# One product per query broadcast, and values of the sample tokens in four column groups of TensorE, in a hybrid decoder step

## The diff under test

The two parts of a query are held in one tile, in rows 0 to 7 and 32 to 39 with zeroes between, and are broadcast by one product over 40 rows with two identity blocks one above the other. In `two_values` each of the four products of a call gets 32 columns of its own and accumulates with nothing; `two_out` copies the first halves out of bank 5 and adds the second halves to them. As every call now takes all of bank 5, it first waits for `two_out` of the call before it.

```diff
-        ident_r = misc("ident_r", [NB], F32R)
+        both_r = misc("both_r", [NB], F32R)
...
             def broadcast_query(n):
...
-                hi, lo = (qx_hi, qx_lo) if n < NB else (q_hi, q_lo)
-                row = ident_r[0:NB, b:b + 1].to_broadcast([NB, P])
-                pe.matmul(bank(4), row, hi[0:NB, :], start=True, stop=False)
-                pe.matmul(bank(4), row, lo[0:NB, :], start=False, stop=True).then_inc(bq_ps, 1)
+                parts = qx_parts if n < NB else q_parts
+                pe.matmul(bank(4), both_r[0:COLS + NB, b:b + 1].to_broadcast([COLS + NB, P]), parts[0:COLS + NB, :],
+                          start=True, stop=True).then_inc(bq_ps, 1)
...
             def two_values(kind, b, weight):
 
+                if b >= 2:
+                    pe.wait_ge(yg_sb, NB // 2 * kind + b // 2)
...
                 for j in range(2):
                     for s in (b, b + 1):
-                        at = COLS * (s % PER)
-                        mm = pe.matmul(bank(5)[at:at + COLS, :], weight[:, j, s, :], vals[:, s % 2, j, :], start=(j == 0),
-                                       stop=(j == 1))
+                        at = COLS * (2 * j + s % 2)
+                        mm = pe.matmul(bank(5)[at:at + COLS, :], weight[:, j, s, :], vals[:, s % 2, j, :], start=True,
+                                       stop=True)
...
             def point(p):
...
-                    if p >= 13:
-                        pe.wait_ge(yg_sb, p - 12)
                     two_values(0, 2 * (p - 11), pm_t)
...
-            link(dve.tensor_copy(ident_r[:, :], ident[:, 0:NB]))
+            link(dve.tensor_tensor(both_r[:, :], ident[:, 0:NB], ident[:, COLS:COLS + NB], ALU.add))
...
                     dve.wait_ge(tp_sb, JOB_QX + 1)
-                    dve.tensor_copy(q_hi[0:NB, :], q_s[0:NB, :])
-                    link(dve.tensor_copy(qx_hi[0:NB, :], qx_s[0:NB, :]))
-                    dve.tensor_tensor(q_lo[0:NB, :], q_s[0:NB, :], q_hi[0:NB, :].bitcast(F32), ALU.subtract)
-                    link(dve.tensor_tensor(qx_lo[0:NB, :], qx_s[0:NB, :], qx_hi[0:NB, :].bitcast(F32), ALU.subtract))
+                    for parts in (q_parts, qx_parts):
+                        link(dve.memset(parts[0:COLS, :].bitcast(F32), 0.0))
+                    dve.tensor_copy(q_parts[0:NB, :], q_s[0:NB, :])
+                    link(dve.tensor_copy(qx_parts[0:NB, :], qx_s[0:NB, :]))
+                    for parts, whole in ((q_parts, q_s), (qx_parts, qx_s)):
+                        link(dve.tensor_tensor(parts[COLS:COLS + NB, :], whole[0:NB, :], parts[0:NB, :].bitcast(F32),
+                                               ALU.subtract))
...
             def two_out(kind, b):
...
                 at = COLS * (b % PER)
-                dve.tensor_copy(y_four[b // PER][at:at + 2 * COLS, :], bank(5)[at:at + 2 * COLS, :]).then_inc(yg_sb, 1)
+                out = y_four[b // PER][at:at + 2 * COLS, :]
+                link(dve.tensor_copy(out, bank(5)[0:2 * COLS, :]))
+                dve.tensor_tensor(out, out, bank(5)[2 * COLS:P, :], ALU.add).then_inc(yg_sb, 1)
```

More of the change, by code:

```diff
@@ L157, in build @@
         qx_s = place("qx_s", "x", 2048, [W])
-        q_lo = place("q_lo", "x", 0, [W], F32R)
-        qx_lo = place("qx_lo", "x", 2048, [W], F32R)
         v_s = place("v_s", "x", 4096, [W])
@@ L216, in build @@
         m_few = place("m_few", "ws", 16384, [KD, COLS])
-        qx_hi = place("qx_hi", "t", 36992 + 4 * 4 * TOK, [W], F32R)
-        q_hi = place("q_hi", "t", 36992 + 7 * 4 * TOK, [W], F32R)
+        qx_parts = place("qx_parts", "t", 36992 + 4 * 4 * TOK, [W], F32R)
+        q_parts = place("q_parts", "t", 36992 + 7 * 4 * TOK, [W], F32R)
         w_br = place("w_br", "t", 53632, [RING, CW, P])
```

## The computation

```python
# cross-attention: 4 heads of 128, 256 memory rows per sample token
s = einsum('bthd,bmhd->bhtm', qx, mk) * (X_HEAD_DIM ** -0.5)
y_x = einsum('bhtm,bmhd->bthd', softmax(s), mv)

# stick-breaking attention: 8 heads of 64, 256 past rows in two pages per sample token
z = einsum('bqhd,bkhd->bhqk', q, k) * (SB_HEAD_DIM ** -0.5) + sb_bias
log_keep = where(causal, log_sigmoid(-z), 0)
a = where(causal, exp(log_sigmoid(z) + reverse_cumsum(log_keep) - log_keep), 0)
y_sb = einsum('bhqk,bkhd->bqhd', a, v)
```

## Baseline

| what | value |
|---|---|
| time, median of three | 1072.69 us |
| span of the profiled execution | 1068.7 us |
| TensorE busy | 1037.7 us (97%) |
| VectorE busy | 579.8 us (54%) |
| TensorE's share of the chain that ended last | 88% |
| TensorE busy, 222 to 290 us (points 0 to 10) | 68.00 of 68 us |
| TensorE busy, 290 to 337 us (points 11 to 15) | 45.24 of 47 us |
| TensorE busy, 366 to 415 us (gates h = 2 to 5) | 48.47 of 49 us |
| granted clock in these stretches | 1.00 |
| TensorE waits for values of the memory, 215 to 450 us | 1.8 us in 2 waits |
| TensorE waits for `mk_t` from VectorE | 1.1 us, once |
| `two_out` copies, 64x512 | 8, 689 ns each |

### One profiled run, no edit

One profiled execution on the slowest core, in us unless ns is written; L12 is line 12 of the kernel. 1 busy time (PEld: TensorE's weight loads), 2 busy tenths in 40 slices (PEclk: granted clock), 3 DMA queues, 4 the chain that ended last, 5 costly groups with the idle time before them and its releaser, 6 DMA issues.

```text
span 1068.7 us, 16269 instructions
## 1 busy us (share of the span) xinstructions
PE 1037.7 (97%) x6650; PEld 696.0 (65%) x6650; DVE 579.8 (54%) x930; ACT 325.4 (30%) x471; POOL 151.4 (14%) x180
## 2 busy tenths in 40 slices
PE   8999999999999999999999999999999999999996
PEld 8999998988868778899777444343333334334432
DVE  5222265887756855544446665555555555555555
ACT  6322233165446544332445011111111111111111
POOL 0000000012312665000000311011111111111100
PEclk9999999999999999999999999999999999999999
DMA  5632231535461242452445999999999999999982
GB/s 202 257 98 95 65 100 59 206 124 189 155 207 62 69 138 99 161 225 108 163 161 200 424 427 424 425 428 426 425 426 427 427 425 427 427 426 425 426 379 84
DMA packets 51274, 278.42 MB, mean 261 GB/s; under 512 B 7542, under 2 KB 7814, under 8 KB 30728
## 3 DMA queue, kind: packets, MB, share of 16 engines
q1 hardware_dynamic: 42360, 254.26, 59.1%
q0 software_dynamic: 6048, 16.86, 4.6%
q10 hardware_dynamic: 2800, 6.36, 1.7%
HBM read 274.09 MB, written 7.48 MB: 263 GB/s over the span
## 4 chain that ended last, share of the span: by engine, by line
PE 88%; DVE 4%; DMA 2%; ACT 2%; issue 2%; POOL 1%; ACTq 0%; SPq 0%; DVEq 0%; POOLq 0%
PE acc_all L802 26%; PE acc_all L1382 21%; PE acc_all L1429 10%; PE acc_all L1404 7%; PE acc_all L948 6%; PE acc_all L769 5%; PE acc_all L1195 3%; PE acc_all L998 1%; DMA vals<-in_cache_mem_v 1%; PE acc_all L1066 1%; PE acc_all L1430 1%; PE acc_all L878 1%; PE acc_all L877 1%; PE acc_all L969 1%; POOL vals L659 1%
## 5 line engine op out<-in xcount | busy, mean ns | idle before, releaser
L802 PE MATMUL acc_all<-xn_hi,w_hi 128*128 128x260 f32 x832 | 171.6, 288 | 6.0 <-DVE gate_sb L2131 2.4
L802 PE MATMUL acc_all<-xn_hi,w_lo 128*128 128x260 f32 x832 | 167.9, 283 | 0.0
L802 PE MATMUL acc_all<-xn_lo,w_hi 128*128 128x260 f32 x832 | 167.8, 283 | 0.0
L2571 DVE TENSOR_TENSOR x<-x,acc_all 128x1024 f32<-128x1024 f32 x127 | 151.5, 1214 | 1.1 <-PE acc_all L1404 1.1
L802 PEld LDWEIGHTS acc_all<-xn_hi,w_hi 128*128 128x128 f32 x832 | 128.9, 189 | 14.0 <-issue 7.0
L802 PEld LDWEIGHTS acc_all<-xn_lo,w_hi 128*128 128x128 f32 x832 | 128.8, 189 | 0.0
L802 PEld LDWEIGHTS acc_all<-xn_hi,w_lo 128*128 128x128 f32 x832 | 128.7, 189 | 0.0
L726 POOL TENSOR_SCALAR spread<-tok_row,slots 128x512 fp32r<-128x512 f32 x32 | 50.1, 1567 | 370.3 <-PE acc_all L1404 370.3
L1961 DVE TENSOR_TENSOR w_lo<-w_raw,w_hi 128x1024 fp32r<-128x1024 f32 x52 | 63.4, 1221 | 67.6 <-ACT w_hi L1567 67.4
L1868 ACT ACTIVATE few<-acc_all,slots 8x512 f32<-8x512 f32 x64 | 43.4, 678 | 152.9 <-PE acc_all L1430 121.0
L1862 ACT ACTIVATE gate_h<-acc_all 128x256 f32<-128x256 f32 x32 | 12.3, 383 | 234.9 <-PE acc_all L769 234.9
(11 more groups left out here) (390 smaller groups left out, 1862.2 us busy)
## 6 DMA issues: line engine op xcount, KB each, us to landing
w_a<-in_w SPq DMA_DIRECT2D x44, 1024.0 KB, 19.3
w_b<-in_w SPq DMA_DIRECT2D x44, 1024.0 KB, 20.2
w_c<-in_w SPq DMA_DIRECT2D x40, 1024.0 KB, 19.9
w_raw<-in_w_in SPq DMA_DIRECT2D x52, 512.0 KB, 3.7
w_a<-in_w SPq DMA_DIRECT2D x11, 2048.0 KB, 20.5
w_b<-in_w SPq DMA_DIRECT2D x11, 2048.0 KB, 20.8
w_c<-in_w SPq DMA_DIRECT2D x10, 2048.0 KB, 20.8
w_br<-in_w_branch SPq DMA_DIRECT2D x24, 256.0 KB, 4.5
```

Of the source, the lines that this page charges most:

```text
L802: mm = pe.matmul(out[:, a, :], w[:, slot, k, :], x[:, k, a * HALF_TOK:(a + 1) * HALF_TOK], start=first, stop=last)
L2571: dve.tensor_tensor(x1[:, t, :], x1[:, t, :], bank(2 * pair, 2), ALU.add).then_inc(back_ok, 1)
```

## Expected

TensorE was taken to bound the kernel, busy almost without a gap at full clock. Broadcasts -3.2, values -5.6 and VectorE's added work +1.3 gave -7.5 us, or 1065.2 us, with a range of 1062.4 to 1068.6 us.

## On the chip

The kernel needs nearly the same time, 0.33% less.

| | kernel before | changed kernel |
|---|---|---|
| median of 18 runs each | 1071.48 us | 1068.27 us (1064.43 to 1069.84) |
| ratio to before | | 0.9967, 95% interval 0.9958 to 0.9976 |
| span of the profiled execution | 1068.7 us | 1067.3 us |
| mean granted clock in that execution | 0.997 | 0.991 |
| TensorE busy | 1037.7 us | 1033.1 us |

The gain is 0.33%, 3.5 us of 1071.48, with an interval of 2.6 to 4.5 us; 7.5 us were forecast. A second series of the same kernel (experiment 5) gave more, 6.0 us (4.1 to 7.9).

A forecast was written before the change was run, and what follows sets the result against it.

The forecast's parts named there:

- 3.2 us from the broadcasts: Broadcasts: 16 second products of 0.23 us each leave, 3.7 us; those at points 12 and 13 give nothing, leaving 3.2 us.
- 5.6 us from six of eight calls with the values: Calls of `two_values`: each saves about 0.93 us, eight times 7.4 us; two calls give nothing, leaving 5.6 us.
- The term for the memsets: VectorE near 197 us: two memsets and three links start the stage behind 1.1 us later; the first branch waits another 0.2 us.
- the first sentence: Point 0 to gate 5: TensorE is busy at full clock; work removed comes off the end unless another wait replaces it.
- VectorE had no slack between 197 and 217 us: From near 197 us to the copy of `mk_t`: VectorE has nearly no slack, so the stage behind starts about 1.1 us later.
- 0.93 us was forecast from sixteen products in a row: A `two_values` call: 16 products in four column groups take 3.64 us, so four take 0.91 us in place of 1.86.
- The calls at h = 2 and h = 4: These two calls give nothing: the projection behind starts only when VectorE has read the branch before, which comes no earlier.
- The new waits for `two_out`: Before each `two_values` call: they cost nothing, as `two_out` is done several microseconds before the next call.
- At points 12 and 13 the loads of the values were the limit: Broadcasts there give nothing, as products behind wait for a values load that starts when the values before are done (8.50 us).

The follow-up runs named there:

- experiment 5: The changed kernel run again with nothing edited, beside the kernel before: 1065.32 us against 1072.03 us, ratio 0.9944 (0.9926 to 0.9962).

## Afterwards

### Why the gain was half of what was forecast

The forecast was 7.5 us: 3.2 us from the broadcasts, 5.6 us from six of eight calls with the values, less 1.3 us for two memsets on VectorE. Measured were 3.5 us (2.6 to 4.5) in one series of 18 runs and 6.0 us (4.1 to 7.9) in another of 6. Two steps failed. The term for the memsets was too small. And the first sentence did not hold in all executions, that TensorE is at full clock there and that what leaves its list comes off the end unless another wait takes its place. The 3.2 and 5.6 us hold together: with the whole change, but the memsets on GpSimd, the kernel was 8.3 us (6.9 to 9.7) faster than before, where the two terms come to 8.8 us.

**The main cause: two memsets on VectorE, ahead of a copy that TensorE waits for.** They were put at 1.1 us, plus 0.2 us for the branch behind. Moved to idle GpSimd, and with nothing else changed, they no longer delayed the stage (it started 28.66 us behind the first projection at 188 us, as before), and the kernel took 1063.77 us, 8.3 us faster than before. By that they cost 4.8 us beside the first series of the changed kernel and 2.3 us beside the second, in place of 1.3; the intervals are apart for the first series only. Seen directly, they are 0.48 us each with 0.16 us of waiting ahead of each, and the stage behind them started 1.9 us later in one profile and 1.2 to 1.3 us in two others. In the 1.9 us a store of `k_out` was in it: VectorE, arriving later, waited another 0.54 us for it. That VectorE had no slack between 197 and 217 us was right. What the memsets cost beyond this direct delay goes with the clock, and that part is not shown to be their doing.

**Stretches of TensorE at half clock.** The profiled execution of the changed kernel has three that the one of before has not. A projection took 7.54 us in place of 6.02 behind a wait of 2.02 us (1.5 us lost). A call with the values took 1.97 us in place of 1.04 around the end of a wait of 1.77 us (0.9 us). Eight products in the routing, 350 us later, took 5.50 us in place of 3.80 (1.7 us, and the span from the output projection to the end was 2.4 us longer). A second profile of the same kernel had only the third; there the stage up to the output projection was 6.4 us shorter than before, where the first had 3.2 us. But single profiles overstate it, as the one of before was an execution with little half clock (0.997, where the 28 runs of before whose clock is known go from 0.991 to 0.998). Over the runs it shows in the mean granted clock: the 18 runs of the changed kernel go from 1064.43 us at 0.997 to 1069.84 us at 0.990. A straight line with one slope, fitted to 85 runs of before, of the changed kernel and of its variants, gives 0.75 us for each 0.001 of mean clock. The means were 0.9928 for the changed kernel's first series, 0.9938 for its second, and 0.9943 and 0.9940 for two series of before (the clocks of the runs of before beside the first series are not on record). The line puts 1.1 us (0.0015 x 0.75 us per 0.001) of the first series' shortfall of 4.0 us on the clock; at one clock of 0.995 it leaves a gain of 5.3 us for the first series, 6.2 us for the second, and 7.3 us with the memsets on GpSimd. At one clock, then, the memsets cost 2.0 and 1.1 us, about the 1.2 to 1.9 us by which the stage started later.

The Trainium skill, page "TensorE: Matmul & The Clock Gate", section "Part 1: The HAM clock gate (the "warmup" mystery)", says that a monitor halves the array's clock after idle time, and that it looks at windows that run free of the kernel, so that the same kernel meets them differently from run to run. These traces agree in part: waits of 2.02 us were followed by a fall in two profiles and waits of 1.39 to 1.75 us were not in others, and the mean clock of identical runs went from 0.990 to 0.997. They go beyond idle time in two places, and there the traces decide. The fall in the routing does not begin behind a long wait: from 560 to 577 us TensorE waited twice, 0.2 us each. And in every profile, that of before too, the clock is at half near 120 us with no wait ahead, where TensorE had been running forty records of one column each.

**The broadcasts.** Twelve of them up to point 11 took 2.5 us off at full clock, as forecast (12 x 0.23 less 0.2 us). With this half of the change alone, memsets on VectorE included, the kernel took 1072.06 us beside 1072.64: what the broadcasts gave, the later start and waits for the values took back. In its profile TensorE waited 1.34 and 2.44 us for the values of points 12 and 13, where before it waited 0.96 and 0.80 us.

**The values.** A call went from 1.91 to 1.07 us, 0.84 us saved where 0.93 us was forecast from sixteen products in a row, 0.5 us less over the six calls that count (and 1.86 less 0.91 is 0.95, not 0.93). Why four products alone take more than a quarter of sixteen, no run separates. The Trainium skill, the same page, section "Measured speedup vs the span model", has three column tiles of 32 at 2.38 times the speed; no run here has three, four against two gave 1.79 times (1.91 / 1.07). The calls at h = 2 and h = 4 gave nothing, as forecast: TensorE waited 0.97 and 0.96 us there for `gate_sb`. The new waits for `two_out` were never the last to end, as forecast. At points 12 and 13 the loads of the values were the limit, as forecast, but they don't take the same time in each execution: 8.50 and 5.88 us before, 9.00 and 6.31 us in the changed kernel's first profile. The second of them took 6.31 to 7.49 us in the five profiles with the memsets on VectorE and 5.88 to 6.80 us in the three without; whether the later start makes it longer is not shown. With the values alone the kernel took 1065.46 us, 7.4 us (6.0 to 8.8) faster than before, more than its term of 5.6 us.

**What stays open.** Whether the change makes the clock fall more often, or the first series had more of it by chance: the means of 0.9928 and 0.9938 differ between two series of one kernel by about as much as from before. Products that nobody reads in three waits went with the highest mean clock of all (0.9953 over six runs, 1064.61 us); in the wait for `mk_t` alone they went with 0.9932 over five, 1066.65 us, no faster than the changed kernel beside it. So it is not shown that filling TensorE's waits holds the clock up. The routing stretch was slow in two profiles of the changed kernel and one of the values alone, and at full clock in the other five; nothing here says why. And of the 4.0 us missing in the first series the larger part is named only by estimate: 1.1 us for the clock, up to 0.6 us for the memsets (1.9 less 1.3), 0.5 us for the calls; the rest is longer waits for loads and the spread between series.

### What to carry to other kernels

Small work added to an engine that looks half idle (VectorE, 54% busy) can cost its full length and more where that engine feeds the bottleneck next: two memsets of 0.48 us started the next stage 1.2 to 1.9 us later. Put it on an engine that is idle at that moment: moved to GpSimd, they brought the kernel from 3.5 or 6.0 us of gain to 8.3 us, about what the broadcasts were worth that they served (3.2 us). When products are taken out of a stretch whose waits are loads, the waits grow (0.96 to 1.34 us at point 12 with one product fewer per broadcast), so count the gain only up to the next load, and look at the granted clock behind each wait that grows. For effects of 0.3%, one profile per kernel misleads: compare mean clocks over many runs, those of the kernel before too, and distances between marks in the trace rather than spans.

### What the runs showed of the hardware

- The same kernel's times went from 1064.4 to 1069.8 us together with a mean granted clock from 0.997 to 0.990, about 0.75 us for each 0.001.
- Four stretches at half clock (as 219 to 222.4 us and 301 to 304.4 us) came at or behind the end of waits of 1.77, 2.02, 2.02 and 2.44 us; behind waits of 1.09, 1.39, 1.42, 1.54 and 1.75 us there was none. One wait of 2.29 us, with products in one wait alone, had none either, so the length of the wait doesn't decide it alone.
- Half clock also came with no long wait ahead: near 120 us in all eight profiles, at or behind the end of forty records of one column each, and in the routing in three of the eight, with waits of 0.2 us ahead.
- A product over 40 rows takes as long as one over 8 rows: 0.494 and 0.491 us for 512 columns.
- A memset of 32x512 float32 takes 0.48 us on VectorE, as long as one of 128x512, and 0.52 us on GpSimd.
